# Alternating the tiles of projections that feed a layer norm with tiles of the neighbouring up projection, in a two-layer decoder step

**Trace summary.** One profiled execution on the slowest core, in us unless ns is written; L12 is line 12 of the kernel. 1 busy time (PEld: TensorE's weight loads), 2 busy tenths in 40 slices (PEclk: granted clock), 3 DMA queues, 4 the chain that ended last, 5 costly groups with the idle time before them and its releaser, 6 DMA issues.

```text
span 1647.9 us, 25878 instructions; the slowest of 8 cores (1639.5 to 1647.9 us)
## 1 busy us (share of the span) xinstructions
PE 1553.1 (94%) x8718; PEld 732.8 (44%) x8718; DVE 872.1 (53%) x1358; ACT 572.4 (35%) x940; POOL 259.9 (16%) x266
## 2 busy tenths in 40 slices
PE   5999988899999999999999899999999999999993
PEld 1444544444444444444444345444444444444441
DVE  2556555558744443434368755668644443443377
ACT  2465682146510301302356322256401302202365
POOL 2100101322000000000264000175000000000362
PEclk9999999999999999999999999999999999999997
DMA  9323017995331133033113000091133033000013
GB/s 144 54 75 52 13 40 187 210 249 90 52 52 27 26 52 52 1 51 52 24 29 52 1 1 8 5 150 23 30 52 52 1 52 52 1 1 1 1 78 135
DMA packets 48673, 91.75 MB, mean 56 GB/s; under 512 B 2960, under 2 KB 22544, under 8 KB 46496
## 3 DMA queue, kind: packets, MB, share of 16 engines
q0 software_dynamic: 27760, 54.69, 20.9%
q1 hardware_dynamic: 20784, 35.40, 7.0%
HBM read 127.07 MB, written 17.70 MB: 88 GB/s over the span
## 4 chain that ended last, share of the span: by engine, by line
PE 77%; DVE 8%; issue 5%; DMA 5%; ACT 3%; POOL 1%; DVEq 1%; SPq 1%; ACTq 0%; POOLq 0%
PE pb L513 62%; DMA gs<-S 4%; PE pb L367 3%; DVE xf L990 3%; PE pb L357 2%; PE pb L518 2%; DVE xf L1000 2%; PE pb L428 2%; PE pb L564 1%; PE pb L566 1%; DMA scf<-cst 1%; PE pb L377 1%; PE pb L284 1%; ACT rst L717 0%; PE pb L470 0%
## 5 line engine op out<-in xcount | busy, mean ns | idle before, releaser
L513 PE MATMUL pb<-xb,ring 128*128 128x512 bf16 x2816 | 611.7, 379 | 4.3 <-DVE hq L1064 4.3
L513 PE MATMUL pb<-hq,ring 128*128 128x512 bf16 x2560 | 574.9, 380 | 0.0
L513 PEld LDWEIGHTS pb<-xb,ring 128*128 128x128 bf16 x2816 | 274.0, 98 | 336.4 <-issue 9.9
L513 PEld LDWEIGHTS pb<-hq,ring 128*128 128x128 bf16 x2560 | 250.1, 98 | 299.4 <-issue 1.8
L747 ACT ACTIVATE sqt<-pb 128x512 f32<-128x512 f32 x264 | 156.9, 595 | 606.4 <-PE pb L513 593.1
L1017 DVE SCALAR_TENSOR_TENSOR hq<-pb,sqt 128x512 bf16<-128x512 f32 x264 | 182.1, 691 | 254.0 <-ACT sqt L747 254.0
L1031 DVE TENSOR_TENSOR xf<-xf,pb 128x512 f32<-128x512 f32 x198 | 136.0, 687 | 169.0 <-PE pb L513 161.7
L1158 POOL TENSOR_SCALAR xb<-xf,prx 128x512 bf16<-128x512 f32 x96 | 152.0, 1585 | 299.6 <-DVE xf L1031 276.5
L1035 DVE SCALAR_TENSOR_TENSOR xf<-xf,prx,pb 128x512 f32<-128x512 f32 x96 | 71.7, 747 | 75.4 <-PE pb L513 75.2
L763 ACT ACTIVATE zsq<-xf,prx 128x512 bf16<-128x512 f32 x96 | 69.2, 721 | 91.5 <-DVE xf L1031 60.6
L1000 DVE TENSOR_TENSOR xf<-xf,rst 128x512 f32<-128x512 f32 x128 | 96.3, 753 | 0.0
(11 more groups left out here) (173 smaller groups left out, 1105.1 us busy)
## 6 DMA issues: line engine op xcount, KB each, us to landing
ring<-mlp_w_up POOLq DMA_DIRECT2D x8, 2048.0 KB, 17.2
ring<-mlp_w_down POOLq DMA_DIRECT2D x8, 2048.0 KB, 15.9
S<-sg SPq DMA_DIRECT2D x16, 512.0 KB, 7.4
xf<-xt SPq DMA_DIRECT2D x4, 2048.0 KB, 16.6
gs<-S SPq DMA_DIRECT2D x16, 512.0 KB, 12.0
yt<-xf SPq DMA_DIRECT2D x8, 1024.0 KB, 3.9
ring<-conv_w_in POOLq DMA_DIRECT2D x3, 2048.0 KB, 15.9
xb<-xt POOLq DMA_DIRECT2D x4, 1024.0 KB, 11.9
```

What stands on the lines that cost most here:

```text
L513: ins = pe.matmul(pb[b][:, :], lhsT=wts(name)[:, c, m * 128:(m + 1) * 128], rhs=src[:, c, :], start=(c == 0), stop=(c == NCH - 1))
```

**Old kernel.**

- median of 3 runs: 1647.61 us (1645.75 to 1837.58)
- profiled execution: its time / its span (slowest core): 1648.96 us / 1647.9 us
- spans of the eight cores: 1639.5 to 1647.9 us
- TensorE matmul busy: 1553.1 us (94%)
- VectorE / ScalarE / GpSimd busy: 53% / 35% / 16%
- chain that ended last: TensorE / VectorE: 77% / 8%
- `dn03`, first matmul to the end of its sample tile: 810.7 to 888.2 us
- `dn13`, the same: 1546.2 to 1621.6 us
- a slab of `conv_w_in`, from issue to landing (median): 15.9 us

**Computes.**

```python
for i in range(DEPTH):                                   # DEPTH = 2, D_MODEL = 1024, D_FF = 4096
    h = gla_mixer(x, ...) if i == 0 else conv_mixer(x, ...)   # ends in o @ w_o, or (bg * conv) @ w_out
    x = layer_norm(ALPHA * x + h, ln1_g[i], ln1_b[i])
    x = layer_norm(ALPHA * x + mlp(x, mlp_w_up[i], mlp_w_down[i]), ln2_g[i], ln2_b[i])

def mlp(x, w_up, w_down):
    return jnp.square(jax.nn.relu(x @ w_up)) @ w_down
```

**Patch.** Only the list is changed; all engines follow it, and no instruction is added or dropped. `wo` with `up00`, and `co` with `up10`: the up projection's first tile comes in front of the sample tile of `wo` or `co` (a lead of 3). `up03` with `dn03`, and `up13` with `dn13`: up 0, up 1, dn 0, up 2, dn 1, up 3, dn 2, up SMP, dn 3, dn SMP (a lead of 1).

```diff
+    def tile(name, t):
+        out.extend((name, t, m) for m in range(1 if t == SMP else NCH))
+
     def plain(name):
-        for t in range(4):
-            out.extend((name, t, m) for m in range(NCH))
-        out.append((name, SMP, 0))
-
-    plain("wo")
-    for name in mlp_stages(0):
+        for t in range(5):
+            tile(name, t)
+
+    def woven(first, second, lead):
+
+        for t in range(5 + lead):
+            if t < 5:
+                tile(first, t)
+            if t >= lead:
+                tile(second, t - lead)
+
+    woven("wo", "up00", 3)
+    for name in mlp_stages(0)[1:6]:
         plain(name)
+    woven("up03", "dn03", 1)
     for t in (0, 1, 2, SMP, 3):
         for m in range(1 if t == SMP else NCH):
             out.extend((name, t, m) for name in ("cg", "h", "bg"))
-    plain("co")
-    for name in mlp_stages(1):
+    woven("co", "up10", 3)
+    for name in mlp_stages(1)[1:6]:
         plain(name)
+    woven("up13", "dn13", 1)
     return out
```

**Predicted.** TensorE was taken to bound the kernel, with gains only where it stands still in layer norm stages. About 10 us saved less 4 us returned, net 6 to 7, takes 1647.6 to about 1641 us, range 1633 to 1649.

**Outcome.** The kernel needs nearly the same time, 0.49% less.

The median is 1638.41 us (1636.82 to 1641.22, 6 runs) against 1646.22 us in the same series before: a ratio of 0.9951, 95% interval 0.9940 to 0.9961, so about 8 us or half a per cent faster. (One run of before, 1837.58 us, was a disturbed execution and is not part of the ratio.) The profiled execution took 1636.82 us, its slowest core spans 1635.8 us. The medians of the eight cores' spans are 1641.6 us before and 1634.4 us after; the slowest core of before had also started `wo` about 3 us later than any core after that was read, which lies ahead of the change, so the medians are the better comparison of the two profiles.

The account below looks back on a forecast made before the run.

Parts of the forecast that it names:

- The mechanism: Down tiles before a layer norm: an up tile between them finishes the variance eight groups before its bank is wanted, removing the stall.
- a latency, not VectorE's throughput: Boundaries between `dn13` tiles: about 2.0 us each, as the next sum's banks wait for variance and last mean subtraction behind ScalarE.
- the two longer stalls: Boundary waits between down tiles: 4.1 us to be saved in `dn03` and about 4.0 us in `dn13`.
- 1 us at four places: Down tiles following up tiles: VectorE falls behind during the up tile, so the first sum waits; 4 us given back in all.
- The 4.3 us at the start of the convolution: First groups of the convolution stage: this wait should stay, as the last tile's layer norm still falls there.
- 1 us each in `wo` and `co`: Sample tile of `wo` and `co`: moving it behind an up tile should remove a short bank wait, perhaps 1 us each.
- The end behind the last matmul: Tail of the kernel after the last matmul: should stay as it was.
- The late weights: Slab refilling `up03`'s slot: takes 15.9 us to land against some 20 us until wanted; might be late by 4 us.
- The strongest way to the other side: Slab 4 us late and VectorE's backlog 3 us at each of four places: about 1654 us; slower by over 2%: 0.02.

**Why the prediction was right.**

The forecast was 1641 us in a range of 1633 to 1649, a gain of 6 to 7 us and no change of more than 2%; 1638.4 us was measured, a ratio of 0.9951. The mechanism was right. Several terms of its sum were not, and that they offset each other was luck.

The main cause: before the change, two prompt tiles of a down projection that feeds a layer norm stood back to back, and the later one's first sum needed PSUM banks that came free only after ScalarE's square of the mean, VectorE's variance and, from the third tile on, the mean subtraction that stood behind the variance in VectorE's order. TensorE stood 1.9 to 2.2 us at such a boundary, and about 1.1 us at the first one, where only the variance was waited for. With an up tile of eight groups in between, that chain is over before the banks are wanted: in the changed trace the first variance is done some 15 us ahead. `up03` with `dn03` went from 133.3 us (135.0 in the cores whose clock fell once) to 130.8, `up13` with `dn13` from 132.7 (134.5) to 130.5.

**In these two pairs it is a latency, not VectorE's throughput.** This was argued ahead of the result and held. With the order of before kept, each tile's squares summed in a bank of their own and the variance made behind the last mean subtraction, the two pairs took 127.6 and 127.4 us, without any alternating. With VectorE's scaling cut to two columns in the order of before, they stayed at 133.3 and 132.7 us (135.0 and 134.5 where the clock fell). The same cut in the changed order gave 127.6 and 127.4 us. The matmuls alone come to 127.6 us in the first pair: two whole stages of 55.25 + 1.87 us and 62 ones-matmuls of 0.216 us (55.25 us by 256). This does not hold for every stage: with the second bank `wo` and `co`, which had the same waits, gained next to nothing, as TensorE then waited for VectorE in the up stages behind them.

**About 5 us out of each pair, and 2.8 us of it back.** The prediction took the two longer stalls off in full, 4.1 and 4.0 us (3.9 were found in `dn13`), and left the 1.1 us at the first boundary of each pair out; that went too. It gave back 1 us at four places, because VectorE falls behind during an up tile. The places were two in each pair, as the trace shows, and each cost 1.4 us rather than 1. Net, a pair gained 2.2 to 2.5 us where the clock had not fallen. That the return is VectorE's backlog is shown by the cut scaling in the changed order, which removes it. The 4.3 us at the start of the convolution stayed, as forecast (4.5 us).

**1 us each in `wo` and `co`: this step failed.** The prediction had the sample tile lose a short bank wait when it moves behind an up tile. `wo` with `up00` took 134.9 us before and 134.9 to 135.1 after, `co` with `up10` 136.7 and 136.5 to 136.6. With only the pairs alternating and the sample tiles left in place the kernel took 1639.3 us, ratio 0.9947 (0.9932 to 0.9961), as with the full change. The sample tile's sum in `wo` merely exchanged a wait of 1.1 us for the mean subtraction for one of 1.3 us for ScalarE's square.

**What the prediction left out and got.** TensorE's waits alone give back some 4.6 us, less than the 6 to 7 that were forecast; the rest came from terms that the forecast did not have. In the stalled stages the clock had fallen for 3.4 us, five times over eight cores in `dn03` and twice in `dn13`, at about 1.7 us each. With the change it fell in neither stage in any core, and twice in the convolution, where the cores that show it are 1.1 us longer. The time is that of the slowest core, so this counts where that core is one that fell; without it the sum would have come out lower than forecast. The end behind the last matmul, forecast to stay, became 0.6 us shorter (26.3 to 25.7 us); why was not tried apart.

**The late weights did not happen, but came near.** The strongest way to the other side was that the slab for the convolution's third factor, now asked for one prompt tile ahead of the stage, lands too late. In the changed trace it was issued at 864.8 us and landed 18.0 us later, and the first group that reads it began at 884.42 us, with no wait for a transfer in the records; that leaves 1.6 us, the least of the six cores that were read (the most is 4.7 us). The issue (durations, then starts), and the group in the timeline:

```profile
L1103 POOL DMA_DIRECT2D ring<-conv_w_in x1: 936/936/936, 864.8 to 864.8; - x1
```

```profile
884.42 7.93 PE L525 MATMUL pb<-xb,ring 128*128 128x512 bf16 x36
```

**What to carry to other kernels.**

When an engine that is otherwise full shows the same short gap at every tile boundary, follow the releaser back to the buffer it holds before counting anyone's work, and look at what stands ahead of the releaser in its own engine's order. Here 2 us a tile were a round trip of PSUM banks through three engines, and cutting the work of the engine named as the releaser changed nothing. Putting independent work in between hides such a round trip, but that work loads the same engines (130.8 us for the pair, 127.6 without any stall). A second bank, with the step that waits moved behind the step that frees, removed the stall whole (127.6 us), but it took a bank from other work, and TensorE then waited for VectorE in other stages: the convolution grew by about 2 us, `wo` and `co` gained next to nothing, and the whole kernel took 1636.0 us against 1638.4 with alternating. So read every stage, not only the one that was mended. Where only a slot's refill time guards a reordering, look at the landing beside the first use: here it had 1.6 us to spare.

**What the runs showed of the hardware.**

The clock fell behind short stalls too. In the slowest core of the kernel before, the group right behind the boundary wait of 2.22 us ran at half the clock, 1.2 GHz, though TensorE had been at work for most of the time in front of it (columns: stretch, length, busy time of PE, PEld, DVE, ACT and POOL, granted clock, share and rate of DMA):

```profile
834.00:854.30 20.30, 17.82 (x82) 8.08 (x83) 16.56 (x26) 12.24 (x18) 12.53 (x8) 1.00 0.01 1
854.30:857.70 3.40, 3.40 (x9) 1.20 (x8) 1.71 (x3) 2.16 (x4) 1.87 (x1) 0.51 0.00 0
857.70:877.00 19.30, 17.40 (x81) 7.84 (x80) 17.01 (x25) 12.71 (x19) 12.07 (x8) 1.00 0.00 1
```

Eight matmuls took 3.39 us there instead of 1.73. Before, five of eight cores show such a fall in `dn03`, at 846 to 854 us, though the waits there are the same in all eight (2.2 us at that boundary); with the order of before and less work for VectorE, where the stall was the same, four do; in the three kernels that alternate the pairs, and in the one with a second bank, none does. With the second bank the clock fell elsewhere: in all eight cores in `up10`, where TensorE waited 1.0 and then 3.0 us for VectorE. The wait alone does not decide whether the clock falls; what else does was not tried.

VectorE's scaling, an operation with both inputs in SBUF, took 0.69 us at 811.00 us and 0.83 us at 812.86 us, when GpSimd's copy was running (the timeline after, above). The Trainium skill says, in "SBUF — State Buffer", section "Who interferes with whom", that a VectorE instruction with two SBUF inputs contends with a GpSimd instruction that reads SBUF; these two rows agree with it.

The Trainium skill's "Perfetto Trace Analysis", section "Optimization Strategy", says that the same gap repeating on the engine that should be full can mean too little SBUF or PSUM for the next tile. The boundary waits of 1.9 to 2.2 us agree: the second bank, with the variance moved behind the mean subtraction, took them away.
